# Reordering a two-layer hybrid decoder on one core: second memory keys and values in the routing, and the order around memory attention, experts, bias rows and differential attention

## The chip, the cores and the metric

The kernel runs on one core of one Trainium2 chip. The metric is the device time of one execution in microseconds (us), the median of several. A core has five engines with queues of their own: TensorE (PE; its weight loads are PEld), VectorE (DVE), ScalarE (ACT), GpSimd (POOL) and SyncE (SP), which here issues most DMAs. Each takes its instructions in order and waits on semaphores.

## The reference, cut to what matters

Two layers over 512 tokens of width 1024, all float32. Each layer adds to the stream `h` an output projection of two things side by side: a token mixer (768 columns) and a cross attention of 4 heads into a memory of 256 rows (256 columns). Then a mixture of 16 experts (4 groups of 4, two experts a token).

```python
for i in range(DEPTH):                       # 2 layers
    hn = rmsnorm(h, norm_mix_g[i])
    kv = mem_n @ w_mem_kv[i]                 # memory keys and values
    if i % 2 == 0:                           # gated linear recurrence, 8 blocks of 96
        tok = rglru_mixer(*split(hn @ w_in_a), ...)
    else:                                    # 6 heads, two softmaxes each, causal, T5 bias
        o = (p[0] - lam * p[1]) @ v          # s = q k^T * scale + bias, p = softmax(s)
        tok = rmsnorm(o, subln_g) * (1.0 - lambda_init)
    mo = memory_attention(q_mem, kv[:, :, 0], kv[:, :, 1])
    h = h + concatenate([tok, mo]) @ w_out[i]
    h = h + hier_moe(rmsnorm(h, norm_ffn_g[i]), ...)
return rmsnorm(h, final_norm_g)
```

## The kernel before, in words

There is a function for each engine, in which the stages stand in order; `build` holds them all, and the order of the work is the order of the calls at the end of each engine's function. Big products are made in three passes of a fast float format: an operand is split into a high part (ScalarE copies it, `high`, L701, `high_cat`, L706, `up_high_part`, L678) and a low part (whole minus high: GpSimd's `low`, L494, and `low_cat`, L499; VectorE's and GpSimd's `up_low_part`, L1072 and L537), and TensorE adds high x high, high x low and low x high.

**Weights.** All weights but the experts' come as units of 1 MB through a ring of three slots (`load_unit`, L375): unit n is loaded when `unit_used` has reached n - 2, its high and low parts stand in slots of their own. Units 0 and 1 are the first memory keys and values (used whole), 2 to 9 the recurrence's inputs, 10 the memory queries, 11 to 14 the output projection (`OUTA`), from 15 on (`INB`) layer 1's input projections, then its memory queries and output projection (`OUTB`). The second memory keys and values (`KV1`) are the last two units, and are not in the ring: SP loads them early into the expert weights' buffer `expw` (L397). Expert weights come in three slots, of which slot 2 is ring slots 0 and 1; its first use waits for `unit_used` (L417), and SP holds everything behind this wait in order.

**Recurrence** (`recurrence`, L1561 on TensorE, L759 on ScalarE, L1108 on VectorE). Eight chunks: input product, gates of the chunk before, gelu product, and behind the chunks 2 to 5 a job of the second memory keys and values each (`second_kv`, L1555: eight products of 256 columns), stored by ScalarE (L737) beside the attention's buffers and copied to their place later (`second_kv`, L740).

**Memory attention** (L1617, L806, L1172). Eight steps of two heads: scores, maximum (VectorE), exponentials (ScalarE), weights (VectorE, L1187), turn (TensorE), copy, values, result. When three or more results are in, ScalarE makes the high parts of pairs of the concatenation and GpSimd the low ones (`low_cat`). In layer 0 ScalarE copies unit 13 ahead of it (`high(OUTA + 2)`, L986), and GpSimd makes the low parts of units 12 and 13 (L582). **Output** (L1673): eight chunks of 128 rows; the first four go pair by pair, then all tiles with the last four.

**Routing** (L1717, L1197): from 20 logits a token VectorE finds groups and experts in many small operations, TensorE counts (L1720), VectorE makes one-hot rows (L1258) and TensorE finds each slot's tokens (`slot_tokens`, L1725). GpSimd then gathers expert 0's rows.

**Experts** (`experts_pe`, L1755): for each expert 24 products up (L1770), turn of the next expert's rows, product down of the last one (L1773, banks 6 and 7), turn of its hidden rows. GpSimd scatters the results; when all are written SP loads them back, and VectorE adds them to `h` (`combine`, L1355). An overflow of an expert over 128 rows has a loop of its own, whose count is zero in this execution. **Behind the experts of layer 0**: lambda and bias rows (`lambda_and_bias`, L1363; `relative_bias`, L1820 and L716: six products, copies and DMAs), then `overflow`, then the norm ahead of layer 1 (`norm(3, ...)`), whose last low rows VectorE makes (L1057), and GpSimd's low parts of units 16 and 17 (L593).

**Differential attention** (L1859, L850, L1375; GpSimd L601). 24 steps: four blocks of 128 queries from the last to the first, so with 512, 384, 256 and 128 keys, six heads each; the scores `E` have three buffers. ScalarE scales the far scores (L859). VectorE:

```python
# scores(i)
last = dve.scalar_tensor_tensor(E[i % 3][:, :, far:nk], S[:, :, far:nk], DH ** -0.5, bias..., ALU.mult, ALU.add)  # L1387
link(dve.tensor_reduce(mx[:, s, :], E[i % 3][:, :, 0:nk], AXX, ALU.max))                                           # L1391
dve.tensor_scalar(nmx[:, s, :], mx[:, s, :], -1.0, None, ALU.mult).then_inc(d_nmx, 1)                              # L1392
# weights(i - 1)
link(dve.reciprocal(rec[:, i % 4, :], rsum[:, s, :]))                                                              # L1401
link(dve.scalar_tensor_tensor(ratio, ..., neglam, ..., ALU.mult, ALU.mult))                                        # L1402
dve.scalar_tensor_tensor(e[:, 0, 0:nk], e[:, 1, 0:nk], ratio, e[:, 0, 0:nk], ALU.mult, ALU.add).then_inc(d_p, 1)   # L1403
```

After each block `subnorm` (L1162) norms six heads: squares, sum and multiplication on VectorE, the power -0.5 on GpSimd (L603).

## Time and profile before

| | |
|---|---|
| median of 3 runs (lowest, highest) | 1009.59 us (1007.98, 1009.69) |
| the profiled execution: its time, its span | 1013.28 us, 1011.2 us |
| mean granted TensorE clock | 0.901 of full speed |
| PE busy | 837.6 us (83%) |
| DVE, ACT, POOL busy | 465.9, 475.8, 388.2 us |
| chain that ended last | PE 68%, DVE 11%, DMA 7%, ACT 5%, POOL 4%, issue 4% |

The span runs from the first to the last instruction; the execution's own time has 2.1 us more around it. Times inside are counted from the start of the span. In order of time: norms and first memory keys and values until 45 us, recurrence and memory queries to 176, memory attention to 210, output and router logits to 270, routing to 286, experts to 459, combining and norm to 501, projections to 622, differential attention to 703, memory attention to 733, output, routing and experts to 981, the end. A row "engine, busy" counts a matmul until its modelled end; "[x <- y]" behind a row is idle time of the engine ahead of it, and what ended it.

### The profile page before, as it was taken

The numbers are of one execution on the slowest core, as the hardware profiler recorded it, in microseconds if no ns is written. First come the engines' busy times: TensorE is split into PE (matmuls) and PEld (weight loads), VectorE is DVE, ScalarE is ACT, GpSimd is POOL, SyncE is SP. The second block draws the span as 40 slices with busy tenths as digits, with TensorE's granted clock in tenths as the row PEclk, the third lists the DMA queues.
The fourth block names the chain that finished last, engine by engine and source line by source line (L and its number), as shares of the span: only waits on it lengthen the run. The fifth ranks groups of instructions, "written<-read, shape, count | busy, mean of one in ns | idle before, by whom it ended". The sixth has DMA issues, their size and how long they took to land.

```text
span 1011.2 us, 10365 instructions
## 1 busy us (share of the span) xinstructions
PE 837.6 (83%) x3928; PEld 609.9 (60%) x3928; DVE 465.9 (46%) x721; ACT 475.8 (47%) x696; POOL 388.2 (38%) x187
## 2 busy tenths in 40 slices
PE   4899999599659999993499999776799389999970
PEld 3666666277447676761377896544478367676740
DVE  1658567614445554433500005887613545554416
ACT  4445566633235565644313225765622146666621
POOL 2510022514045767543623440022332145767532
PEclk9899999699869999996599999875799779999995
DMA  7331225110738999967125222000010749999826
GB/s 281 112 138 61 89 68 212 50 64 0 264 126 300 344 365 354 374 233 273 31 84 208 84 84 83 1 1 1 1 63 5 298 165 348 346 376 361 318 91 249
DMA packets 35666, 174.57 MB, mean 173 GB/s; under 512 B 8320, under 2 KB 10016, under 8 KB 19360
## 3 DMA queue, kind: packets, MB, share of 16 engines
q1 hardware_dynamic: 23600, 152.10, 40.3%
q0 software_dynamic: 9984, 19.13, 5.4%
q10 hardware_dynamic: 2032, 2.67, 0.8%
q8 instruction: 32, 0.52, 0.2%
q14 instruction: 18, 0.15, 0.0%
HBM read 164.82 MB, written 24.25 MB: 187 GB/s over the span
## 4 chain that ended last, share of the span: by engine, by line
PE 68%; DVE 11%; DMA 7%; ACT 5%; issue 4%; POOL 4%; SPq 0%; DVEq 0%; POOLq 0%; PEldq 0%; ACTq 0%
PE ps L1484 35%; PE ps L1770 18%; PE ps L1682 7%; DMA ring<-in_units 4%; PE ps L1732 3%; POOL ring_low L496 2%; DMA arena<-expert_rows 1%; DVE small L1391 1%; PE ps L1497 1%; DVE expw L1187 1%; ACT ring_high L704 1%; DMA xs_all<-xs_rows,small 1%; PE ps L1636 1%; DVE h L1359 1%; POOL hnT_low L508 1%
## 5 line engine op out<-in xcount | busy, mean ns | idle before, releaser
L496 POOL TENSOR_TENSOR ring_low<-ring,ring_high 128x2048 fp32r<-128x2048 f32 (+1 forms) x22 | 99.3, 4518 | 110.0 <-ACT ring_high L704 109.9
L1484 PE MATMUL ps<-expw,memT 128*128 128x512 f32 (+1 forms) x288 | 122.7, 570 | 3.2 <-ACT arena L936 2.9
L1484 PE MATMUL ps<-expw_low,ring_high 128*96 128x512 f32 (+1 forms) x256 | 105.8, 413 | 10.7 <-issue 8.1
L1484 PE MATMUL ps<-hnT_low,ring_high 128*96 128x512 f32 (+1 forms) x256 | 101.0, 394 | 0.0
L1484 PE MATMUL ps<-expw_low,ring_low 128*96 128x512 f32 (+1 forms) x256 | 100.9, 394 | 0.0
L704 ACT ACTIVATE ring_high<-ring 128x2048 fp32r<-128x2048 f32 (+1 forms) x27 | 48.1, 1784 | 91.6 <-DMA ring<-in_units 90.3
L1770 PE MATMUL ps<-ring_high,arena_low 128*128 128x512 f32 x240 | 81.7, 409 | 2.8 <-DVE arena_low L1289 2.8
L1484 PEld LDWEIGHTS ps<-expw,memT 128*128 128x128 f32 x288 | 52.2, 190 | 51.2 <-issue 50.4
L540 POOL TENSOR_TENSOR expw_low<-expw,arena_low 128x2048 fp32r<-128x2048 f32 x12 | 61.8, 5153 | 37.7 <-ACT arena_low L684 37.7
L1770 PE MATMUL ps<-expw_low,arena_low 128*128 128x512 f32 x176 | 71.6, 407 | 0.0
L1770 PE MATMUL ps<-arena_low 128*128 128x512 f32 x192 | 65.6, 414 | 4.7 <-DVE arena_low L1289 4.7
L1075 DVE TENSOR_TENSOR expw_low<-expw,arena_low 128x2048 fp32r<-128x2048 f32 x12 | 33.0, 2747 | 74.2 <-ACT arena_low L684 74.2
L1484 PEld LDWEIGHTS ps<-expw_low,ring_high 128*96 128x96 f32 (+1 forms) x256 | 45.3, 177 | 30.3 <-issue 15.4
L540 POOL TENSOR_TENSOR ring_low<-ring,ring_low 128x2048 fp32r<-128x2048 f32 x10 | 48.7, 4870 | 36.5 <-ACT ring_low L684 36.5
L540 POOL TENSOR_TENSOR expw_low<-expw,ring_high 128x2048 fp32r<-128x2048 f32 x10 | 48.6, 4858 | 32.1 <-ACT ring_high L684 32.1
L1387 DVE SCALAR_TENSOR_TENSOR expw<-ps,memT 128x512 f32<-128x512 f32 (+1 forms) x16 | 9.9, 618 | 109.7 <-PE ps L1867 109.7
L1770 PEld LDWEIGHTS ps<-ring_high,arena_low 128*128 128x128 f32 x240 | 46.7, 195 | 13.0 <-DVE arena_low L1289 3.3
L1484 PEld LDWEIGHTS ps<-hnT_low,ring_high 128*96 128x96 f32 (+1 forms) x256 | 45.3, 177 | 15.0 <-issue 2.1
L1484 PEld LDWEIGHTS ps<-expw_low,ring_low 128*96 128x96 f32 (+1 forms) x256 | 45.2, 177 | 14.2
L920 ACT ACTIVATE arena_low<-ps 128x1024 fp32r<-128x1024 f32 x32 | 32.8, 1024 | 44.3 <-PE ps L1732 44.3
L521 POOL TENSOR_TENSOR small<-small 128x1 f32<-128x1 f32 x22 | 16.0, 732 | 96.9 <-DVE small L1080 96.9
L1289 DVE TENSOR_TENSOR arena_low<-ps,arena_low 128x1024 fp32r<-128x1024 f32 x32 | 39.2, 1225 | 29.3 <-ACT arena_low L920 29.3
(249 smaller groups left out, 1876.5 us busy)
## 6 DMA issues: line engine op xcount, KB each, us to landing
expw<-in_experts SPq DMA_DIRECT2D x76, 1024.0 KB, 9.6
ring<-in_units SPq DMA_DIRECT2D x29, 1024.0 KB, 4.8
ring<-in_experts SPq DMA_DIRECT2D x20, 1024.0 KB, 9.7
arena<-expert_rows SPq DMA_DIRECT2D x16, 512.0 KB, 7.4
xs_rows<-arena SPq DMA_DIRECT2D x8, 512.0 KB, 11.8
h<-in_x SPq DMA_DIRECT2D x4, 512.0 KB, 10.4
expw<-in_units SPq DMA_DIRECT2D x2, 1024.0 KB, 7.8
out<-xs_all SPq DMA_DIRECT2D x4, 512.0 KB, 2.6
```

Of the source, the lines that this page charges most:

```text
L496: pool.tensor_tensor(part(ring_lo, n), part(ring, n), part(ring_hi, n).bitcast(F32), ALU.subtract).then_inc(unit_lo, 1)
L508: pool.tensor_tensor(hn_lo[:, :, cols], hnT[:, :, cols], hn_hi[:, :, cols].bitcast(F32), ALU.subtract).then_inc(rows_lo, 1)
L521: pool.tensor_tensor(rstd[:, t:t + 1], msq[:, t:t + 1], mhalf[:, 0:1], ALU.pow).then_inc(n_rs, 1)
L540: pool.tensor_tensor(up_lo[e % SLOTS][1], up_raw[e % SLOTS][1], up_hi[e % SLOTS][1].bitcast(F32), ALU.subtract).then_inc(up_low[1], 1)
L704: act.activation(part(ring_hi, n), part(ring, n), ACT.Copy).then_inc(unit_hi, 1)
L920: act.activation(xgT_hi, ps[:, 0:2, :].rearrange("p b (k t) -> p (b k) t", k=KC // 2), ACT.Copy).then_inc(x_hi, 1)
L1075: dve.tensor_tensor(up_lo[e % SLOTS][0], up_raw[e % SLOTS][0], up_hi[e % SLOTS][0].bitcast(F32), ALU.subtract).then_inc(up_low[0], 1)
L1289: dve.tensor_tensor(xgT_lo, ps[:, 0:2, :].rearrange("p b (k t) -> p (b k) t", k=KC // 2), xgT_hi.bitcast(F32), ALU.subtract).then_inc(x_lo, 1)
L1484: ins = mm(dst, lhsT, rhs, start=(k == 0), stop=(k == len(pairs) - 1))
L1682: ins = mm(bank(2 * t + b), lhsT, rhs, start=(j == 0 and k == 0), stop=(j == chunks - 1 and k == 2))
L1732: ins = nc.tensor.transpose(ps[:, k // 4, (k % 4) * P:(k % 4 + 1) * P], xg[s][:, k * P:(k + 1) * P], ident[:, :])
L1770: ins = mm(bank(4 + e % 2), lhsT, rhs, start=(n == 0), stop=(n == len(pairs) - 1))
```

## The change

What it does, part by part: (1) `KV1` becomes ring units 15 and 16, and the later units move up by two; the four jobs are made in layer 0's routing and stored straight where they are used, and ScalarE's copies go. SP's waits on the old place go too. (2) In memory attention ScalarE copies unit 13 after the last pair but one, GpSimd makes the low part of unit 12 and of one pair of the concatenation, and of the last two output units only behind the attention; VectorE makes the low parts of the other three pairs behind it (`low_cats`). So in both layers. (3) The bias products go into the last six expert steps of layer 0, with bank 3, the lambda sums into step 8; the last expert's down product uses banks 0 and 1, in both layers. (4) GpSimd makes the low parts of the first three projection units of layer 1 right behind the experts; ScalarE copies two of them ahead of the overflow. (5) In the differential attention GpSimd takes the weights and the block's last multiplication, `E` and `rsum` get four buffers, `Osb` two; the maximum is negated as it is made; TensorE's turn, values and block turn and ScalarE's copies come one step later.

```diff
-INB = OUTA + 4
+KV1 = OUTA + 4
+INB = KV1 + 2
...
-    return n - 2
+    return n - 2 if n < KV1 else n - 4
... SP
-            for j in range(2):
-                sp.dma_start(kv1_w[j], units[KV1 + j, :, :]).then_inc(kv1_in, 16)
             for n in range(INA + RING, OUTA + 2):
                 load_unit(n)
-            sp.wait_ge(job_mm, 8)
             load_up(0, 0)
...
-            load_unit(OUTA + 3)
+            for n in range(OUTA + 3, INB):
+                load_unit(n)
...
-                if L == 0:
-                    sp.wait_ge(act_link, RB + 2)
... GpSimd
-            for n in range(OUTA + 1, INB):
-                low(n)
-                if n == OUTA + 2:
-                    for j in range(CAT_PAIRS):
-                        low_cat(0, j)
+            low(OUTA + 1)
+            low_cat(0)
+            pool.wait_ge(m_oev, MS)
+            low(OUTA + 2)
+            low(OUTA + 3)
             up_low_part(0, 0)
             powers(2)
             expert_rows(0)
-            low(INB)
+            for n in range(INB, INB + RING):
+                low(n)
             overflow_rows(0)
             powers(3)
-            low(INB + 1)
-            low(INB + 2)
...
+            def subnorm(b):
                 pool.wait_ge(d_ms, b + 1)
+                if b >= 1:
+                    pool.wait_ge(d_ot, 2 * b)
                 pool.tensor_tensor(orstd, ossq, mhalf[:, 0:HEADS], ALU.pow).then_inc(d_rs, 1)
+                pool.wait_ge(d_rs, b + 1)
+                pool.tensor_tensor(On, Osb[b % 2], orstd.unsqueeze(2).to_broadcast([P, HEADS, P]), ALU.mult).then_inc(d_on, 1)
+            def weights(i):
+                b, hd = STEPS[i]
+                nk, e = (b + 1) * P, E[i % 4]
+                pool.wait_ge(d_rec, i + 1)
+                pool.tensor_tensor(ratio[:, 0:1], rec[:, i % 4, 1:2], rsum[:, i % 4, 0:1], ALU.mult).then_inc(d_ratio, 1)
+                pool.wait_ge(d_ratio, i + 1)
+                pool.tensor_scalar(e[:, 1, 0:nk], e[:, 1, 0:nk], ratio[:, 0:1], neglam, ALU.mult, ALU.mult).then_inc(d_scaled, 1)
+                pool.wait_ge(d_scaled, i + 1)
+                pool.tensor_tensor(e[:, 0, 0:nk], e[:, 0, 0:nk], e[:, 1, 0:nk], ALU.add).then_inc(d_p, 1)
+            for i in range(len(STEPS)):
+                weights(i)
+                if i % HEADS == 3 and i > HEADS:
+                    subnorm(i // HEADS - 1)
+                if i == 3 * HEADS + 2:
+                    low(OUTB + 1)
... ScalarE, routing and experts
                 act.activation(rg_e, rg_e, ACT.Exp).then_inc(r_pexp, 1)
+                if L == 0:
+                    second_kv_job(0)
...
+                if L == 0:
+                    for j in range(1, 4):
+                        second_kv_job(j)
...
+                    if L == 0 and e >= BIAS_STEP:
+                        relative_bias(e - BIAS_STEP)
... VectorE
+            def low_cats(L):
+                for j in range(1, CAT_PAIRS):
+                    pair = slice(2 * j, 2 * j + 2)
+                    dve.wait_ge(cat_high, j + 1 + CAT_PAIRS * L)
+                    dve.tensor_tensor(cat_lo[:, pair, :], cat[:, pair, :], cat_hi[:, pair, :].bitcast(F32), ALU.subtract
+                                      ).then_inc(cat_lows, 1)
...
-                    link(dve.tensor_reduce(mx[:, s, :], E[i % 3][:, :, 0:nk], AXX, ALU.max))
-                    dve.tensor_scalar(nmx[:, s, :], mx[:, s, :], -1.0, None, ALU.mult).then_inc(d_nmx, 1)
+                    dve.tensor_reduce(nmx[:, s, :], E[i % 4][:, :, 0:nk], AXX, ALU.max, negate=True).then_inc(d_nmx, 1)
...
-                    link(dve.reciprocal(rec[:, i % 4, :], rsum[:, s, :]))
-                    link(dve.scalar_tensor_tensor(ratio, rec[:, i % 4, 1:2], neglam, rsum[:, s, 0:1], ALU.mult, ALU.mult))
-                    dve.scalar_tensor_tensor(e[:, 0, 0:nk], e[:, 1, 0:nk], ratio, e[:, 0, 0:nk],
-                                             ALU.mult, ALU.add).then_inc(d_p, 1)
+                    dve.reciprocal(rec[:, i % 4, :], rsum[:, i % 4, :]).then_inc(d_rec, 1)
... TensorE
-                    if 2 <= c < 6:
-                        second_kv(c - 2)
...
+                if L == 0:
+                    second_kv(0)
                 pe.wait_ge(r_sel, 1 + L)
...
+                if L == 0:
+                    second_kv(1)
                 for e in range(AHEAD):
                     slot_tokens(L, e, 2 * e)
+                if L == 0:
+                    second_kv(2)
+                    second_kv(3)
+                    pe.wait_ge(job_ev, jobs[0])
...
-                    if e >= 1:
+                    if 1 <= e < NE - 1:
                         pe.wait_ge(e_yev, e + NE * L)
...
-                    down_tile(e % 2).then_inc(e_down, 1)
+                    down_tile(e % 2, 6 if e < NE - 1 else 0).then_inc(e_down, 1)
...
+                    if L == 0 and e >= BIAS_STEP:
+                        relative_bias(e - BIAS_STEP)
...
-                    if i >= 2:
-                        values(i - 2)
-                    if 1 <= i <= n:
-                        turn(i - 1)
+                    if i >= 3:
+                        values(i - 3)
+                    if 2 <= i <= n + 1:
+                        turn(i - 2)
```

## Rows read from the trace of the kernel before

**Rows 1.** Windows: us, busy and instructions of each engine, PEclk, DMA share, GB/s.
```profile
63.80:77.10 13.30, 13.00 (x54) 8.32 (x53) 7.32 (x11) 8.57 (x11) 0.00 (x0) 1.00 0.23 80
93.90:110.50 16.60, 16.45 (x69) 11.34 (x68) 10.21 (x15) 9.42 (x13) 1.05 (x2) 1.00 0.23 76
276.00:286.00 10.00, 1.78 (x25) 1.30 (x26) 6.40 (x21) 0.00 (x0) 4.03 (x4) 0.50 0.51 173
623.87:703.36 79.49, 55.92 (x278) 37.22 (x274) 67.98 (x147) 51.60 (x152) 13.11 (x5) 0.75 0.03 12
```

**Rows 2.** Chain of waits in the experts of layer 0: start us, us, what.
```profile
290.15 7.88 PE ps L1770 x24
...
313.40 5.50 PE ps L1770 x24
```

**Rows 3.** Chain of waits from the recurrence into the first memory attention.
```profile
82.96 9.22 PE ps L1484 x40
...
176.31 5.04 DMA ring<-in_units
...
185.85 4.71 DVE expw L1187
```

**Rows 4.** Timeline of TensorE: first rows turned for the experts, last product down.
```profile
285.81 1.97 PE L1732 MATMUL ps<-ident,xs_all 128*128 128x128 f32 x8 [2.25 <-DMA xs_all<-xs_rows,small]
...
455.15 3.67 PE L1484 MATMUL ps<-expw,memT 128*128 128x512 f32 x8 [1.43 <-ACT arena L936]
```

**Rows 5.** Timeline of VectorE in the first memory attention.
```profile
185.65 0.17 DVE L1185 RECIPROCAL small<-small 128x2 f32<-128x2 f32 x1 [2.51 <-ACT expw L813]
...
191.25 0.69 DVE L1187 TENSOR_TENSOR expw<-expw,small 128x512 f32<-128x512 f32 x1
...
199.95 2.06 DVE L1187 TENSOR_TENSOR expw<-expw,small 128x512 f32<-128x512 f32 x1
```

**Rows 6.** Timeline of GpSimd there.
```profile
181.02 8.97 POOL L496 TENSOR_TENSOR ring_low<-ring,ring_high 128x2048 fp32r<-128x2048 f32 x2
```

**Rows 7.** Groups by line: out<-in, count | busy us, mean ns | idle before, releaser.
```profile
L508 POOL TENSOR_TENSOR hnT_low<-hnT,expw_low 128x1024 fp32r<-128x1024 f32 x4 | 9.4, 2354 | 4.9 <-ACT expw_low L690 4.9
...
L1827 PE MATMUL ps<-hnT 32*128 32x384 f32 x12 | 6.3, 647 | 0.1
...
L603 POOL TENSOR_TENSOR small<-small 128x6 f32<-128x6 f32 x4 | 5.3, 1330 | 78.3 <-DVE small L1168 78.3
...
L597 POOL TENSOR_SCALAR_AFFINE_SELECT memT<-memT 128x1536 f32<-128x1536 f32 x1 | 1.5, 1502 | 0.0
```

**Rows 8.** Timelines of VectorE and GpSimd between the layers.
```profile
476.49 1.28 DVE L1360 SCALAR_TENSOR_TENSOR h<-arena,small,h 128x1024 f32<-128x1024 f32 x1
...
494.22 6.83 DVE L1057 TENSOR_TENSOR hnT_low<-hnT,expw_low 128x1024 fp32r<-128x1024 f32 x2
...
494.50 10.97 POOL L496 TENSOR_TENSOR ring_low<-ring,ring_high 128x2048 fp32r<-128x2048 f32 x2
```

**Rows 9.** Windows of one step of differential attention each, 512, 384, 256, 128 keys.
```profile
630.21:633.38 3.17, 2.82 (x16) 1.69 (x16) 3.03 (x7) 2.96 (x9) 0.00 (x0) 1.00 0.00 0
642.24:645.02 2.78, 2.44 (x15) 1.35 (x13) 2.64 (x7) 2.53 (x8) 0.00 (x0) 1.00 0.00 0
660.84:663.21 2.37, 1.68 (x14) 1.14 (x13) 2.23 (x8) 2.37 (x10) 0.00 (x0) 1.00 0.00 0
690.61:692.32 1.71, 0.76 (x2) 0.50 (x2) 1.57 (x7) 0.96 (x4) 0.00 (x0) 0.50 0.00 0
```

**Rows 10.** Line 1403, VectorE's weights: ns min/median/max, first and last start, forms.
```profile
L1403 DVE SCALAR_TENSOR_TENSOR expw<-expw,small x16: 351/551/754, 615.3 to 699.4; 128x512 f32<-128x512 f32 x4, 128x384 f32<-128x384 f32 x4, 128x256 f32<-128x256 f32 x4, 128x128 f32<-128x128 f32 x4
```

**Rows 11.** Timelines of GpSimd and VectorE in the differential attention, 256 keys.
```profile
674.66 4.60 POOL L496 TENSOR_TENSOR ring_low<-ring,ring_high 128x2048 fp32r<-128x2048 f32 x1 [5.52 <-ACT ring_high L704]
...
674.80 0.68 DVE L1387 SCALAR_TENSOR_TENSOR xs_all<-ps,memT 128x512 f32<-128x512 f32 x1
...
676.24 3.05 DVE L1392 TENSOR_SCALAR small<-small 128x2 f32<-128x2 f32 x1
```

180 lines of the change are left out of this document (91 added, 89 removed).

## The prediction, made before the changed kernel ran

> **What bounds the kernel now.** I read the page first, then the windows by stage, the chain of waits, and the timelines of the places the diff touches. TensorE is the busiest engine, but stages differ. In the recurrence it is never idle: a channel chunk takes 13.3 us, and 16.6 us where a job of the second memory keys and values (below: a KV job) is queued behind it [rows 1]. The expert loops are TensorE's too: passes of 5.50 us follow one another with small gaps [rows 2]. In the differential attention VectorE is busy 68.0 of 79.5 us, TensorE 55.9, ScalarE 51.6, GpSimd 13.1 [rows 1], so VectorE sets the step. Memory attention is a chain through four engines in which nothing is full. In the routing TensorE has 1.78 us of work in 10 us, at a granted clock of 0.50, the 1.2 GHz level [rows 1].
>
> The profiled execution is 1013.28 us, 3.7 above the median of three runs, 1009.59. I sum against the profiled execution and take the difference off the median.
>
> **KV jobs leave the recurrence.** Each costs 16.6 - 13.3 = 3.3 us; four give **-13.3**. Cover for the elementwise chain shrinks with it: in a 16.6 us chunk VectorE is busy 10.2 and ScalarE 9.4, which still fits 13.3, as the first row, without a job, shows (13.0 TensorE of 13.3) [rows 1]. Bound: from -10 (the chain is late once or twice) to -13.3. Their 2 MB also leave the loads; nothing waited for those.
>
> **KV jobs enter the routing.** One goes ahead of the wait for the selection, one ahead of the one-hot products, two ahead of the first expert. A job takes some 3.4 us at full clock (a chain piece of 9.22 is one job and a projection, run together [rows 3]). The first two fill waits, perhaps 0.5 us is left over. The last two are 7 us, of which 2.25 are the wait for the gathered rows [rows 4]: 5 us late. Back comes clock: TensorE is no longer idle before the first expert, whose turn took 1.97 and whose pass 7.88 us at low clock, against 5.50 for a pass at the high level [rows 2, 4]; 2.4 us and about 1 us on the turn. Half a time one stretch of low clock will still fall into the jobs, about 1 us. The next expert's turn and the storing of its rows (some 3 us) stay. **+2.5** with the lost backlog. Expert 2's two loads now wait until the ring slots of both KV units are free, some 27 us later; they are needed two expert steps on, so I cost them at nothing; their cover is these steps, some 20 us. Bounds: 0 (clock stays high throughout) to +13 (all jobs at half clock, where each would take 7 us).
>
> **First memory attention.** ScalarE used to wait 5.04 us for ring unit 13 and copy it before the first softmax [rows 3]; the copy moves to the sixth step. The first weights on VectorE, 0.69 us elsewhere, took 4.71 [rows 3, 5]: they stood behind GpSimd's two low parts, 8.97 us from 181.0 to 190.0 [rows 6]. Now one low part of these runs there, to 185.5, so the weights end about 186.2 instead of 190.5: **-4.3**. Three later weights took up to 2.06 us because GpSimd made low parts of the concatenation [rows 5]; three of the four pairs go to VectorE after the attention, where the output product's first two pairs hide them. Of at most 4 us of stretch about 2 were on the path and a good part goes; the copy added to ScalarE costs some 1 us of it back: -1.1. Together **-5.4**, bounds -2 to -8. GpSimd's unit 13 now starts behind the whole attention, but TensorE needs it with unit 14, two pairs of 11 us later, and unit 14's load, copy and low part set that already: 0.
>
> **Experts of layer 0.** Six bias products move from behind the last expert into the last six steps. The twelve records average 647 ns, mostly at low clock [rows 7]; in warm TensorE a product (two records) is about 0.5 us. The loop is TensorE's, so **+2.8**; bounds 0 to +6. ScalarE gets a copy and a DMA issue a step, which fit its idle time. The last down product goes to free banks and drops the 1.43 us wait for ScalarE's copy [rows 4], of which I leave 0.5 for the wait for the hidden rows: -0.95 in each layer, **-1.9**.
>
> **Between the layers.** VectorE's last two low parts took 6.83 us beside GpSimd's 10.97 [rows 8]; alone they would be under 3. The low parts of the second and third projection unit, made there so far, now go right after the last scatter: that gives 4. But three low parts of 4.6 us now meet VectorE's four combining operations, which read two SBUF tiles each. If the two engines take turns, 13.8 + 4 x 1.3 = 19 us pass from the scatter to the second combined tile, about 2.8 us later than its old end at 477.8 [rows 8]. The six writes of bias rows no longer share the DMA engines with the combined rows' loads. Sum **-1.5**, bounds -6 to +4.
>
> **Differential attention.** A step at 512, 384, 256, 128 keys takes 3.17, 2.78, 2.37, 1.71 us, VectorE nearly full; there are six of each [rows 9]. VectorE keeps the score operation, the maximum and the reciprocal: at 512 keys 3.17 less the weights' 0.75, the ratio and the separate negation, 2.17; similarly 1.9, 1.6, 1.1 (the weights take 754 ns at most, 351 at least [rows 10]). ScalarE is next with 2.96 and 2.53 us at the wide steps [rows 9]; by its kinds of instruction I take 1.7 and 1.35 for the narrow. GpSimd gets three operations a step, which no row of it shows. Its two-input operations take 4.60 us for 2048 [rows 11] and 2.354 for 1024 elements [rows 7], so about 1.28 for 512, 0.2 of it fixed. A one-input one takes 1.502 for 1536 [rows 7]. So the ratio costs 0.2, the scaling 0.6 or, as a two-input one, 1.3, the sum 1.28, and two hand-overs 0.2: 2.3 us at 512 keys, and 1.9, 1.5, 1.1; upper ends 3.3, 2.7, 2.15, 1.6. I take the lower, as the one-input row is nearest to a scaling. With three block ends (power 1.33 [rows 7] and a multiplication of 768, 1.8) and one low part of 4.6 GpSimd comes to 41 + 9.7 + 4.6 = 55 us, a little above ScalarE's 51.6. VectorE reached 68.0/79.5 = 0.855; 55/0.855 = 64.5, with the extra lag at the end 65. **-14.5**. Upper end: 58.5 + 14 = 73 us of GpSimd, stage 75 to 77, -3; lower end: ScalarE's 51.6 and six of filling, -21.
>
> This rests on VectorE's three remaining operations running beside GpSimd. At 674.66 a low part of 4.60 us starts on GpSimd; a score operation that reads PSUM and one SBUF tile starts 0.14 later and takes its usual 0.68, while a negation of two elements then takes 3.05 [rows 11]; a reciprocal took 0.17 inside the long low parts [rows 5]. The diff removes just the kinds that were held. The Trainium skill, page "Perfetto Trace Analysis", section "Optimizing Scalar/DVE Operations", warns that GpSimd and VectorE share an SBUF read port, so that moving work between them might not help. By that the stage would not be 65 but about 102 us, the slower rival below.
>
> **Second memory attention and output.** The same three stretched weights go but one; the block's final multiplication is slower on GpSimd, but no longer holds VectorE ahead of the next maximum: **-3**, bounds 0 to -5. Output as in layer 0: 0.
>
> **Sum:** -13.3 + 2.5 - 5.4 + 2.8 - 1.9 - 1.5 - 14.5 - 3 = **-34.3**: 979.0 for the profiled execution, 975.3 against the median.
>
> **Rivals.** (a) *GpSimd and VectorE take turns in the differential attention.* VectorE's 2.17 and GpSimd's 2.3 and so on add: 6 x (4.5 + 3.8 + 3.1 + 2.2) = 82, block ends 3 x 5.3, low part 4.6: 102 us against 79.5, so +22.5 in place of -14.5: 1012, **slower**. It decides once the stage passes 79.5 + 19.8 = 99 us. For it: tiny operations held for 3.05 us. Against: the score operation of 0.68 in the same rows. 3%. (b) *GpSimd becomes the bound*, its scaling as dear as two inputs: -3 in place of -14.5, 986.5. Nothing excludes it but one row of another operation. 15%. (c) *The KV jobs run at low clock* and hold the first expert: +13 in place of +2.5, 986. For it: the clock is 0.50 throughout the routing now; against: it is so because TensorE is idle there. 12%. (d) *The clean case*: ScalarE bounds the differential attention and the KV jobs hide: 967. 8%. (e) *The KV removal does nothing*, because the elementwise chain takes 16.6 us anyway: 988. Against: the chunk of 13.3. 2%.
>
> **How the numbers follow.** The forecast has 60%; its own spread is some 5 us either way. The low end, 966, takes in (d); the high end, 989, takes in (b) and (c) and leaves out (a) and their sums. 0.2% (2 us) is about what a measurement of this kernel can tell from no change. Only (a) gives a time at or above that: faster 0.96, same 0.01, slower 0.03.
>
> **What would show it.** Chunks of the recurrence all at 13.3 us; two KV jobs of 3.5 us, not 7, ahead of the first expert, and its pass near 5.5; no wait for a ring load before the first softmax and first weights by 186 less the 13 us gained; a bias product of about 0.5 us in each of the last six expert steps; in the differential attention GpSimd at 80% or more, its three operations 2.3 us at 512 keys, VectorE's score operations unstretched, the stage at 65 us. The forecast is wrong if that stage is over 72 us, if VectorE's maximum or reciprocal is held by GpSimd, or if the first expert starts over 8 us late.

## The result, and the profile of the changed kernel

The changed kernel takes 998.84 us (median of four runs, 997.31 to 1001.62), the kernel before on the same chip 1009.64: a ratio of 0.989, 95% interval 0.986 to 0.992. It is faster by 10.8 us, not by 34.3, and lies above the predicted range. The profiled execution took 1001.62 us, with a span of 999.9 at a mean clock of 0.913; before it was 1013.28, 1011.2 and 0.901. Both lie above their medians, by 2.8 and 3.6 us.

The first step is a table of stages. The cuts are starts of TensorE's operations in the timelines of the two profiles; the columns add up to the spans.

| from, to | before | changed | difference |
|---|---|---|---|
| first gates, first memory scores (recurrence) | 118.4 | 113.9 | -4.5 |
| to the output product (first memory attention) | 30.4 | 27.2 | -3.2 |
| to the third expert's pass (output product, routing) | 102.4 | 108.5 | +6.1 |
| to the last expert's pass | 131.2 | 136.3 | +5.1 |
| to the first differential scores | 164.3 | 160.5 | -3.8 |
| to the first memory scores (differential attention) | 94.7 | 86.0 | -8.7 |
| to the output product (second memory attention) | 30.3 | 27.2 | -3.1 |
| to the third expert's pass | 101.9 | 102.3 | +0.4 |
| to the last expert's pass | 131.2 | 131.2 | 0.0 |
| ahead of the first gates and behind the last pass | 106.4 | 106.8 | +0.4 |

In windows (columns as in [rows 1]) there are a chunk of the recurrence, the end of the routing, the differential attention in the cut of [rows 1] (79.49 us there), and two steps, at 384 and at 512 keys:

```profile
93.24:107.67 14.43, 14.13 (x59) 9.11 (x58) 10.56 (x15) 8.95 (x12) 1.05 (x2) 1.00 0.26 87
276.00:286.00 10.00, 8.96 (x36) 7.03 (x35) 0.00 (x0) 0.77 (x2) 1.99 (x2) 0.83 0.25 84
623.32:694.15 70.83, 49.48 (x279) 34.38 (x278) 43.49 (x76) 49.93 (x152) 52.09 (x76) 0.82 0.03 14
639.50:642.10 2.60, 2.41 (x18) 1.66 (x16) 1.72 (x3) 2.52 (x8) 1.85 (x3) 1.00 0.00 0
625.25:628.00 2.75, 1.78 (x8) 0.95 (x9) 1.96 (x5) 2.70 (x7) 2.38 (x4) 0.93 0.05 21
```

VectorE's loop in the recurrence has a period of 14.43 us, more than the 13.3 us of a chunk without a KV job. TensorE looks full in that window (14.13 of 14.43), but it works there on 59 instructions where a chunk has 54 [rows 1]: it is running ahead. The two steps of the differential attention shown belong to ScalarE now (2.52 of 2.60, 2.70 of 2.75), and over the whole stage no engine is full.

**Recurrence.** The timelines of VectorE and of ScalarE over one period (brackets: idle time before, and what ended it):

```profile
106.00 1.76 DVE L1180 TENSOR_TENSOR ring_low<-ring,ring_high 128x1536 fp32r<-128x1536 f32 x1 [3.48 <-ACT ring_high L721]
107.67 0.68 DVE L1161 SCALAR_TENSOR_TENSOR arena<-arena,ps 96x512 f32<-96x512 f32 x1
...
116.25 0.68 DVE L1155 SCALAR_TENSOR_TENSOR xs_all<-xs_all,arena 96x512 f32<-96x512 f32 x1
120.42 1.76 DVE L1180 TENSOR_TENSOR ring_low<-ring,ring_high 128x1536 fp32r<-128x1536 f32 x1 [3.48 <-ACT ring_high L721]
```
```profile
116.36 0.63 ACT L795 ACTIVATE arena<-arena 96x512 f32<-96x512 f32 x1 [5.38 <-DVE arena L1154]
117.01 1.28 ACT L797 ACT_TABLE_LOAD   x1
118.31 0.63 ACT L797 ACTIVATE arena<-arena 96x512 f32<-96x512 f32 x1
118.84 1.47 ACT L721 ACTIVATE ring_high<-ring 128x1536 fp32r<-128x1536 f32 x1
```

From the scan's start VectorE works to 116.93; ScalarE answers with a tanh, a table load, a square root and a unit's high part; VectorE waits 3.48 us for that copy, makes the low part, and only then begins the next scan. VectorE is idle for a quarter of the loop, ScalarE for over a third, and the loop is still full. TensorE, at 13.3 us a chunk, ran ahead until its lead was used up: its gates start every 13.29 us until 128.43, then at 143.70 and 158.57. Two GpSimd low parts also stretched the three convolution operations of the last two chunks, 2.31 us elsewhere, to 6.87 and 6.47. First VectorE and GpSimd at the earlier place, then TensorE's waits for the convolution (sum, times, longest):

```profile
136.78 6.87 DVE L1139 SCALAR_TENSOR_TENSOR arena<-arena,vec 96x512 f32<-96x512 f32 x3
```
```profile
136.89 4.64 POOL L493 TENSOR_TENSOR ring_low<-ring,ring_high 128x2048 fp32r<-128x2048 f32 x1
```
```profile
PE ps L1614 <- DVE arena L1139: 9.1, 2, 7.4
```

**First memory attention.** Against [rows 3, 5, 6] the wait ahead of the first softmax is gone, one low part stands beside the first weights, and one of the concatenation's beside a later one (1.83 us, at 188.18):

```profile
178.30 3.03 DVE L1207 TENSOR_TENSOR expw<-expw,small 128x512 f32<-128x512 f32 x1
```
```profile
176.26 4.51 POOL L493 TENSOR_TENSOR ring_low<-ring,ring_high 128x2048 fp32r<-128x2048 f32 x1
```

**Routing.** The chain of waits, where [rows 2] had 290.15 for the first pass:

```profile
275.15 5.51 PE ps L1512 x20
...
281.21 3.71 PE ps L1512 x16
...
285.38 1.11 PE ps L1768 x8
...
288.84 7.34 PE ps L1806 x24
...
311.55 3.45 PE ps L1806 x15
```

The third and fourth KV job hold the first expert's turn to 285.38. The rows were issued at 272.92 and land 4.8 us later by the list of DMA issues (its median), about 277.7.

**Experts of layer 0.** A bias product and the pass behind it:

```profile
424.75 0.84 PE ps L1865 x2
425.59 5.71 PE ps L1806 x24
```

**Between the layers** GpSimd's three low parts now hold the first combining operation, 1.28 us in [rows 8]:

```profile
471.61 7.24 DVE L1390 SCALAR_TENSOR_TENSOR h<-arena,small,h 128x1024 f32<-128x1024 f32 x1 [16.35 <-DMA arena<-expert_rows]
```
```profile
464.35 13.41 POOL L493 TENSOR_TENSOR ring_low<-ring,ring_high 128x2048 fp32r<-128x2048 f32 x3
```

**Differential attention.** GpSimd's ratio, scaling and sum at 512 keys, as priced; and the longest stall of the stage, 8.59 us between two score operations (675.24 and 683.83), on VectorE and GpSimd:

```profile
625.41 0.19 POOL L609 TENSOR_TENSOR small<-small 128x1 f32<-128x1 f32 x1 [8.84 <-DVE small L1431]
625.71 0.77 POOL L611 TENSOR_SCALAR expw<-expw,small 128x512 f32<-128x512 f32 x1
626.56 1.27 POOL L613 TENSOR_TENSOR expw<-expw 128x512 f32<-128x512 f32 x1
...
679.38 4.50 POOL L493 TENSOR_TENSOR ring_low<-ring,ring_high 128x2048 fp32r<-128x2048 f32 x1
```
```profile
679.59 4.33 DVE L1190 TENSOR_SCALAR small<-small 128x6 f32<-128x6 f32 x1
```

Scaling and adding to six numbers, 0.17 us elsewhere, ends when GpSimd's low part does.

### The profile page after: what moved, and what is told of

It reads as the page before. It is cut to its first block, busy times and chain, and to the rows that moved or that the text cites. A ratio compares the mean times of both kernels' runs of the same rounds, so it can differ in the third digit from the quotient of the medians.

```text
span 999.9 us, 10377 instructions
## 1 busy us (share of the span) xinstructions
PE 833.0 (83%) x3928; PEld 605.3 (61%) x3928; DVE 452.6 (45%) x651; ACT 471.7 (47%) x694; POOL 417.9 (42%) x257
## 4 chain that ended last, share of the span: by engine, by line
PE 61%; DVE 13%; ACT 9%; DMA 6%; POOL 5%; issue 5%; SPq 1%; DVEq 0%; POOLq 0%; ACTq 0%; PEldq 0%
PE ps L1512 28%; PE ps L1806 18%; PE ps L1707 7%; DMA ring<-in_units 4%; PE ps L1768 3%; POOL ring_low L493 2%; ACT ring_high L721 2%; DVE arena L1139 2%; DMA arena<-expert_rows 1%; DVE h L1390 1%; PE ps L1525 1%; ACT L797 1%; DVE arena L1166 1%; PE ps L1662 1%; POOL hnT_low L505 1%
## 5 line engine op out<-in xcount | busy, mean ns | idle before, releaser
L493 POOL TENSOR_TENSOR ring_low<-ring,ring_high 128x2048 fp32r<-128x2048 f32 (+1 forms) x22 | 97.3, 4428 | 120.9 <-ACT ring_high L721 96.5
L1512 PE MATMUL ps<-expw,memT 128*128 128x512 f32 x256 | 115.3, 593 | 0.6 <-ACT memT L947 0.6
L1512 PEld LDWEIGHTS ps<-expw,memT 128*128 128x128 f32 x256 | 46.3, 190 | 47.4 <-issue 47.2
L1512 PEld LDWEIGHTS ps<-expw_low,ring_high 128*96 128x96 f32 (+1 forms) x256 | 45.3, 177 | 29.3 <-issue 14.5
L1419 DVE SCALAR_TENSOR_TENSOR expw<-ps,memT 128x512 f32<-128x512 f32 (+1 forms) x12 | 7.7, 643 | 118.0 <-PE ps L1905 113.1
L526 POOL DMA_INDIRECT xs_all<-xs_rows,small x32 | 36.0, 1125 | 42.4 <-DVE small L1293 37.0
## 6 DMA issues: line engine op xcount, KB each, us to landing
h<-in_x SPq DMA_DIRECT2D x4, 512.0 KB, 10.2
```

What stands on the lines that cost most here:

```text
L493: pool.tensor_tensor(part(ring_lo, n), part(ring, n), part(ring_hi, n).bitcast(F32), ALU.subtract).then_inc(unit_lo, 1)
L526: pool.indirect_dma_start(xg[e % NT], None, xs_d, bass.IndirectOffsetOnAxis(ap=idxi[:, e:e + 1], axis=0), bounds_check=T - 1, oob_is_err=F ...
L1512: ins = mm(dst, lhsT, rhs, start=(k == 0), stop=(k == len(pairs) - 1))
```

## The experiments

All runs, with the stages that they are about (cuts as above; stages from one profiled execution each, times are medians). Where the code of a stage is the same, the profiles of these runs differ by up to 2.2 us in the recurrence, 2.9 in output and routing and 1.9 in the differential attention (86.0 to 87.9 in six of them); the expert loop repeats within 0.1. The kernel before, run beside each group of experiments, had medians from 1008.2 to 1009.6 us, so between groups a difference of time of 1 or 2 us means nothing.

| run | time, us | ratio to before | recurrence | output, routing | experts | differential |
|---|---|---|---|---|---|---|
| before | 1009.64 | | 118.4 | 102.4 | 131.2 | 94.7 |
| changed | 998.84 | 0.989 (0.986-0.992) | 113.9 | 108.5 | 136.3 | 86.0 |
| e1 | 993.35 | 0.984 (0.983-0.986) | 106.7 | 111.4 | 136.3 | 87.9 |
| e2 | 990.44 | 0.982 (0.980-0.984) | 102.5 | 111.2 | 136.3 | 87.8 |
| e3 | 992.85 | 0.985 (0.983-0.987) | 112.3 | 102.6 | 136.3 | 86.3 |
| e4 | 994.13 | 0.986 (0.984-0.987) | 114.3 | 102.8 | 136.3 | 87.9 |
| e5 | 995.18 | 0.986 (0.982-0.991) | 114.3 | 109.2 | 131.2 | 87.9 |
| e6 | 995.49 | 0.986 (0.981-0.991) | 113.8 | 108.8 | 136.3 | 83.0 |
| e7 | 999.20 | 0.991 (0.987-0.994) | 112.5 | 108.8 | 136.3 | 85.7 |
| e8 | 1005.33 | 0.996 (0.994-0.999) | 112.4 | 108.7 | 136.3 | 94.4 |
| e9 | 976.45 | 0.967 (0.965-0.969) | 102.4 | 102.7 | 131.2 | 83.1 |
| e10 | 1001.17 | 0.992 (0.990-0.995) | 112.4 | 109.7 | 136.3 | 85.9 |
| e11 | 1004.67 | 0.996 (0.994-0.997) | 114.3 | 108.8 | 136.3 | 89.3 |
| e12 | 1009.55 | 1.001 (0.999-1.003) | 118.5 | 100.1 | 131.2 | 94.0 |
| e13 | 997.45 | 0.987 (0.984-0.991) | 112.3 | 111.2 | 136.3 | 82.5 |
| e14 | 976.35 | 0.967 (0.964-0.970) | 102.5 | 104.7 | 131.2 | 81.1 |
| e15 | 996.98 | 0.987 (0.983-0.991) | 112.3 | 109.3 | 136.3 | 81.4 |
| e16 | 1003.03 | 0.993 (0.990-0.996) | 114.4 | 109.7 | 136.3 | 89.5 |
| e17 | 971.64 | 0.961 (0.957-0.964) | 102.5 | 102.4 | 131.2 | 78.0 |

### The recurrence: e1, e2, e12

```
-                    if INA + RING + c < QMA:
-                        n = INA + RING + c
+                    n = INA + RING + c - 1
+                    if c >= 1 and n < QMA:
```

> Changed kernel with one edit: in the recurrence VectorE makes each weight unit's low part behind the decay of the next step, not behind the copy of the high part of its own step. Theory (the elementwise loop of VectorE and ScalarE, 14.43 us a chunk, holds TensorE, whose chunk is 13.3, because the low part waits for ScalarE's copy and the next scan stands behind it): the loop falls below 13.3 us, VectorE's wait of about 3.5 us ahead of the low part goes, and the memory queries start about 5 us earlier than 161.9; the two GpSimd low parts of 4.6 us beside the convolutions still cost something; time about 994 against 998.8. Rival 1 (only the two GpSimd low parts beside the convolutions hold the gates of chunks 6 and 7): no change, 998.8. Rival 2 (the chunks without a KV job are limited by something else than either): no change here and in the next run.

The stage lost 7.2 us and the kernel 5.5. VectorE's low part fills a gap that was there, and the scan follows with no wait:

```profile
108.96 1.76 DVE L1180 TENSOR_TENSOR ring_low<-ring,ring_high 128x1536 fp32r<-128x1536 f32 x1
110.64 0.68 DVE L1161 SCALAR_TENSOR_TENSOR arena<-arena,ps 96x512 f32<-96x512 f32 x1
```

For e2 also:

```
-    return INA + RING <= n < QMA
+    return INA + RING <= n <= OUTA
...
-                if c == RB - 3:
-                    low(QMA)
-                if c == RB - 2:
-                    low(OUTA)
```

> The edit of the run before, and VectorE makes also the low parts of units 10 and 11, which GpSimd made beside the convolutions of chunks 6 and 7 (6.9 and 6.5 us instead of 2.3). Theory: all chunks at 13.3 us, gates of chunk 7 no longer late, memory queries about 10 us earlier than 161.9, time about 989. Rival 1 (only these two low parts cost): the same 989, but with nothing gained by the run before. Rival 2 (neither): 998.8.

Another 4.2 us of the stage and 2.9 of the time. The convolutions take 2.31 us again, gates follow each other at 13.29 us up to chunk 6, and both named costs are shown.

> The kernel before, KV jobs in the recurrence, with the one edit that VectorE makes the units' low parts behind the decay of the next step. In the changed kernel this edit gave 5.5 us. Theory (with a KV job a chunk takes TensorE 16.6 us, more than the loop of VectorE and ScalarE, 14.4, so this loop bound nothing before): within 1 us of the kernel before, gates of chunk 7 at 163.3 still. Rival (the loop took 16.6 us in the kernel before, and was its bound): 5 us faster or more.

No change, as expected: behind a 16.6 us chunk the loop bound nothing. So the KV jobs' removal uncovered it.

### The KV jobs in the routing: e3, e4

```
                 for e in range(AHEAD):
                     slot_tokens(L, e, 2 * e)
+                    if L == 0 and e in (1, 3):
+                        second_kv(2 + e // 2)
                 if L == 0:
-                    second_kv(2)
-                    second_kv(3)
...
-                kind(bank(first[j % 2])[:, 0:MEM], 2 - j % 2, whole_unit(n), j % 2)
+                kind(bank(first[j % 2])[:, 0:MEM], (2, 1, 2, 2)[j], whole_unit(n), j % 2)
```

> Changed kernel with one edit: the third KV job stands behind the first pair of one-hot products and the fourth behind the second pair, instead of both behind the third pair, and the fourth no longer waits for the storing of the third. Theory (the last two jobs, 5.5 at half clock and 3.7 us and a wait of 0.5, hold the first expert some 7.8 us past the landing of its rows): both end about 5 us earlier, the first expert's turn starts at about 280.5 instead of 285.4, time about 994.5. Rival (what holds the first expert is the gathered rows, which would come later with the second pair's index): turn at 285 still, 998.8.

```profile
268.30 3.70 PE L1512 MATMUL ps<-ring,memT 128*128 128x256 f32 x16
...
272.04 3.70 PE L1512 MATMUL ps<-ring,memT 128*128 128x256 f32 x16
...
276.21 1.09 PE L1768 MATMUL ps<-ident,xs_all 128*128 128x128 f32 x8
```

The stage is back at 102.6. The gain is a little more than expected, as the third job no longer falls into a stretch of low clock (3.70 us against 5.39 in the changed kernel).

For e4 `second_kv` keeps only the wait for its unit and the release of the slot, `second_kv_job` nothing.

> Changed kernel without the second memory keys and values: the four KV jobs and their storing are left out (their loads stay), so the second memory attention reads the first one's keys and values. Theory (the jobs cost 6.2 us in the routing, net of the clock they bring): from the start of the output product to the third expert's pass 102.7 us as in the kernel before, instead of 108.7; time about 993. Rival (the jobs fill waits and the delay comes from loads and slots): under 2 us gained, 997 or more.

102.8 us with no KV job at all: in the spread form (102.6) the four jobs cost nothing that can be seen within the 2.9 us by which this stage varies.

### The bias products: e5

```
-                    if L == 0 and e >= BIAS_STEP:
-                        relative_bias(e - BIAS_STEP)
                 down(NE - 1)
...
+            for hd in range(HEADS):
+                relative_bias(hd)
             pe.wait_ge(b_ev, HEADS)
```

> Changed kernel with the six bias products back behind the last expert's down product (into two banks in turn), ScalarE's copies and issues behind its copies of the projection units. Theory (a product costs TensorE 0.84 us and 0.17 us at the start of the next pass, six of them 5.1 us, and nothing pays for it between the layers): third to last pass of layer 0 back to 131.2 from 136.3 us, time about 994. Rival (the early products pay between the layers, where the bias rows' writes and ScalarE's copies stood ahead of the norm): that stretch grows by the same 4 to 5 us, time 998.8.

The passes are back at 131.2, and the time fell by 3.7 us. The stretch from the last pass to the first differential scores is 162.0 us; it is 162.0 to 163.8 in the four runs with this edit (e5, e9, e14, e17) and 160.4 to 162.0 in the others of the changed kernel. So of 5.1 us perhaps 1 to 2 are paid back between the layers, though the two ranges touch: the theory holds, not in full.

### The differential attention: e6 to e8, e10, e11

In e6 VectorE makes the ratio and one two-input operation for the weights, as before:

```
-                    dve.reciprocal(rec[:, i % 4, :], rsum[:, i % 4, :]).then_inc(d_rec, 1)
+                    link(dve.reciprocal(rec[:, i % 4, :], rsum[:, i % 4, :]))
+                    link(dve.scalar_tensor_tensor(ratio[:, 0:1], ...))
+                    dve.scalar_tensor_tensor(e[:, 0, 0:nk], e[:, 1, 0:nk], ratio[:, 0:1], e[:, 0, 0:nk],
+                                             ALU.mult, ALU.add).then_inc(d_p, 1)
```

> Changed kernel with the ratio and the weighted sum of the differential attention back on VectorE as in the kernel before (one operation of two inputs in place of GpSimd's scaling and sum); the fused negation, the fourth buffer, the longer lag and GpSimd's block ends stay. From the first scores of the differential to the first of the memory attention: before 94.7, changed 86.0 us. Theory (the negation of 24 steps and the block ends' multiplications had freed VectorE already, the move of the weights is worth about half): 90 us, time about 1003. Rival (the move is all of it): 94.7, time 1007.5. Rival (VectorE was not the bound any more once relieved of the small operations): 86, 998.8.

All three theories fell. With the weights back on VectorE the stage is *shorter*, by 3.0 us against the changed kernel's profile and up to 4.9 against others with the same code; e9, with the same edit, repeats it (83.1). The times alone would not show it, as their intervals overlap. Windows of e6, the whole stage and a step at 384 and at 512 keys:

```profile
624.86:692.66 67.80, 50.54 (x279) 35.39 (x279) 59.59 (x122) 50.37 (x152) 13.09 (x7) 0.80 0.03 14
642.01:644.58 2.57, 2.38 (x18) 1.62 (x16) 2.46 (x6) 2.54 (x8) 0.00 (x0) 1.00 0.00 0
627.84:630.80 2.96, 2.06 (x16) 1.66 (x16) 2.85 (x6) 2.57 (x7) 0.00 (x0) 1.00 0.00 0
```

At 384 keys ScalarE has 2.54 us and VectorE 2.46 with all its weights. Taking the weights away leaves ScalarE's step, and it is 2.60. At 512 keys VectorE sets 2.96, and without the weights ScalarE sets 2.75, so little was to be had there either. Where the 3.0 us are lost is shown under e13 to e16.

e7 takes one line from GpSimd's loop, and VectorE makes the same difference at `i == 2 * HEADS + 5`:

```
-                if i == 3 * HEADS + 2:
-                    low(OUTB + 1)
```

> Changed kernel with the low part of the second output unit, 4.5 us of GpSimd in the 128-key steps, made by VectorE one block earlier. Theory (GpSimd's queue is the bound in the narrow steps, and a 4.2 us stretch of the chain stands under this low part): differential attention 86.0 to 82, time about 995. Rival (ScalarE, 51 of 73 us busy and without a gap in the 384-key steps, is the bound throughout): 86, 998.8.

No gain, though not by the rival's reason alone: the stall only moved. Beside VectorE's low part (2.58 us) GpSimd's power took 3.39 instead of 1.33:

```profile
665.49 3.39 POOL L606 TENSOR_TENSOR small<-small 128x6 f32<-128x6 f32 x1
```
```profile
665.09 2.58 DVE L1448 TENSOR_TENSOR ring_low<-ring,ring_high 128x2048 fp32r<-128x2048 f32 x1
```

In e8 VectorE runs `scaled(b)`, the waits and the multiplication, which leave GpSimd:

```
+                    if i % HEADS == 4 and i > HEADS:
+                        scaled(i // HEADS - 1)
```

> Changed kernel with the block ends' multiplication of 768 elements, 1.47 us of GpSimd three times and once in the memory attention, back on VectorE, one step behind the squares. Theory (a block end of 2.8 us on GpSimd stands on the chain of waits three times): differential attention 86.0 to about 83, memory attention of layer 1 0.5 us shorter, time about 995.5. Rival 1 (ScalarE is the bound): 998.8. Rival 2 (the multiplication reads SBUF and is held beside GpSimd, and with it the next maximum): 1 to 3 us slower, 1001.

Slower by 6.5 us, and the stage by 8.4: rival 2's direction, and far more than its size. VectorE waited three times for GpSimd's power ahead of the multiplication, 9.2 us in all. e10 is e6 with the same edit:

> The changed kernel with the weights of the differential attention on VectorE, and the block ends' multiplication on VectorE as well, one step behind the squares; only the power stays on GpSimd. From first scores to first memory scores 83.0 us without the second edit. With the weights on GpSimd this edit cost 8.4 us. Theory (it cost so much because VectorE stood at the power, which GpSimd made behind the weights in its queue): here, with an empty GpSimd queue, it costs only its own duration and the power's, about 1 to 1.5 us a block, stage 86 to 87, time 999. Rival (the block end on VectorE costs the same whatever GpSimd does): stage 91, time 1003.5.

There it costs 2.9 us of the stage (5.7 of the time), and VectorE's waits for the power are gone. So in e8 most of the price is the place of the power, behind the weights in GpSimd's queue with VectorE waiting at it.

e11 is e6 with the maximum as before:

```
-                    dve.tensor_reduce(nmx[:, s, :], ..., negate=True).then_inc(d_nmx, 1)
+                    link(dve.tensor_reduce(mx[:, s, :], ...))
+                    dve.tensor_scalar(nmx[:, s, :], mx[:, s, :], -1.0, None, ALU.mult).then_inc(d_nmx, 1)
```

> The changed kernel with the weights of the differential attention on VectorE, and the maximum's negation as an operation of its own, as before the change. Steps at 512, 384, 256 and 128 keys are 2.97, 2.56, 2.19 and 1.50 us with the fused one, 3.17, 2.77, 2.37 and 1.71 in the kernel before. Theory (VectorE sets the step, and the fused negation is the whole of the 0.2 us): steps back at the values of before, stage 83.0 to 87.5, time 1000. Rival (the fourth buffer and the longer lag make up the 0.2): steps and stage unchanged, 995.5.

Steps of 3.16, 2.77, 2.38 and 1.71 us again, stage 89.3. The fused negation is worth 6.3 us of the stage. What is left of the -8.7: 94.7 to 89.3, -5.4, is the buffers, the lag and the block ends together, which no run takes apart; -6.3 the negation; +3.0 the weights on GpSimd. Each is a difference of single profiles, good to some 2 us.

### Why GpSimd's share doesn't pay: e13, e15, e16

The traces tell in which steps it is lost. In microseconds from TensorE's first turn of a block to its first of the next (in the last block to its last turn), by keys:

| | 512 | 384 | 256 | 128 |
|---|---|---|---|---|
| changed | 20.2 | 17.5 | 15.1 | 16.2 |
| e1, e5: same code here | 20.1 | 17.5 | 17.5 | 15.7 |
| e6, weights on VectorE | 19.5 | 18.4 | 17.6 | 10.5 |
| e7, low part on VectorE | 20.1 | 17.5 | 19.1 | 12.0 |

Against e6, GpSimd's share gains 1 to 3 us in the blocks of 384 and 256 keys together and loses 5 to 6 in the last, the block of the 8.59 us stall. It isn't the clock: in the last block this was 0.69 in the changed kernel and 0.58 in e6.

e13 leaves out GpSimd's scaling:

```
-                pool.tensor_scalar(e[:, 1, 0:nk], ..., ratio[:, 0:1], neglam, ALU.mult, ALU.mult).then_inc(d_scaled, 1)
-                pool.wait_ge(d_scaled, i + 1)
```

> Changed kernel with GpSimd's scaling of the second map left out (the sum adds it unscaled, so the differential attention's weights are others). First scores to first memory scores 86.0 us in the changed kernel. GpSimd's part of a step is shorter by 0.85, 0.75, 0.63 and 0.53 us, 24 steps 16.6 us. Theory (the way through GpSimd is on the path of many steps, as TensorE's next scores stand behind the transpose that waits for it): stage 86 to 78, time about 991. Rival (ScalarE's queue bounds the stage): 86, time 998.8, at most 2 us less from the block ends.

16.6 us less in GpSimd's queue gave 3.5 us of the stage, between theory and rival: the wide steps kept their 2.60 us, which is ScalarE's.

In e15 `subnorm(b)` only counts up `d_on` for the first three blocks.

> Changed kernel with GpSimd's power and multiplication of the first three block ends of the differential attention left out (TensorE transposes what lies there; the squares and their mean stay). First scores to first memory scores 86.0 us in the changed kernel, 82.5 with the scaling left out. Theory (in the 512- and 384-key steps ScalarE sets 2.6 us and more whatever GpSimd does, in the narrow ones a block end of 2.85 us in GpSimd's queue holds the next weights, TensorE's transpose and the scores behind it, some 2 to 3 us each time): stage 86 to 79, time about 992. Rival (ScalarE bounds all steps): stage 85 to 86, time 998 to 999.

4.6 us, of which 1.6 in a step of the first block ahead of any block end. These belong to the clock: from 627.3 to 631.6 it was 0.60 in the changed kernel, and at the same place of e15 1.00. So the block ends cost about 3 us in all, not 2 to 3 each. The 8.59 us stall stayed.

e16 moves one line from VectorE to GpSimd, ahead of the power:

```
-                dve.tensor_scalar(ossq, ossq, 1.0 / P, EPS, ALU.mult, ALU.add).then_inc(d_ms, 1)
+                pool.tensor_scalar(ossq, ossq, 1.0 / P, EPS, ALU.mult, ALU.add).then_inc(d_mean, 1)
```

> Changed kernel with the block ends' scaling and offset of the mean square, six numbers, on GpSimd ahead of its power instead of on VectorE behind the reduction. On VectorE the three in the differential attention took 0.90, 0.17 and 4.33 us. Theory (VectorE's small operation is held while GpSimd works, at worst for a whole low part of 4.5 us, and everything stands behind it): the 8.6 us stall falls to 4.5, the stage from 86.0 to about 82, time about 995. Rival (the step behind it waits for GpSimd's low part through its weights anyway): 86, 998.8.

The stall named fell from 8.59 to 4.23 us, yet the kernel became 4.2 us slower. The intervals overlap (0.986 to 0.992 and 0.990 to 0.996), and the profile with the stage of 89.5 is the execution of 1006.88 us, 3.9 above the median; that the edit did not help is clear. Its trace shows a new stall a block earlier: TensorE's transpose waited for GpSimd's sum, the clock was 0.50 from 658 to 662, and the scores queued behind it held VectorE for 5.38 us. That it came because VectorE was free earlier and met GpSimd's backlog is my reading, and no run tests it. TensorE, VectorE and the window:

```profile
657.88 0.90 PE L1917 MATMUL ps<-ident,xs_all 128*128 128x128 f32 x3 [2.32 <-POOL xs_all L616]
```
```profile
661.26 0.69 DVE L1421 SCALAR_TENSOR_TENSOR xs_all<-ps,memT 128x512 f32<-128x512 f32 x1 [5.38 <-PE ps L1907]
```
```profile
658.00:662.00 4.00, 4.00 (x17) 3.02 (x18) 0.70 (x2) 1.72 (x6) 3.08 (x5) 0.50 0.00 0
```

### Together: e9, e14, e17

> Changed kernel with five edits together: VectorE's low parts behind the decay of the next step, units 10 and 11 on VectorE, the KV jobs spread between the one-hot pairs, the bias products behind the experts, and the weights of the differential attention back on VectorE (scaling and sum as one operation). If the four costs found so far are separate, their gains add: 8.4 + 6.0 + 3.7 + 3.4 = 21.5 us from 998.8, 977. Rival (they overlap, as the clock or a shared wait gives part of each back): 983 to 988.

976.45, 22.4 us less than the changed kernel where 21.5 was the sum of the parts: the four gains are separate and add up. e14 gives GpSimd only the steps with odd `i`, and TensorE waits for the engine that made the step:

```
-                    pe.wait_ge(d_p, i + 1)
+                    pe.wait_ge((d_pv, d_p)[i % 2], i // 2 + 1)
```

> The five edits of the combined kernel, but with every second step's weights on GpSimd instead of all on VectorE. Theory (VectorE, which sets 2.97 us at 512 keys with all weights and 1.9 with none, averages 2.5, and GpSimd has two steps' time for each of its own): stage 83.1 to 78, time about 971.5 against 976.45. Rival (each GpSimd step still holds TensorE's queue, and VectorE's two-input operation is stretched beside GpSimd's): 83 or more, 976 to 979.

The stage lost 2.0 us, about what it varies by, and the time nothing: by the time the rival. In its longest stall a ratio of one number on VectorE stood beside GpSimd's low part:

```profile
656.69 3.37 DVE L1437 SCALAR_TENSOR_TENSOR small<-small 128x1 f32<-128x1 f32 x1
```
```profile
655.53 4.51 POOL L494 TENSOR_TENSOR ring_low<-ring,ring_high 128x2048 fp32r<-128x2048 f32 x1
```

e17 is e14 with the edits of e16 and e7, the latter's at `i == 3 * HEADS + 1`:

> The kernel with every second step's weights on GpSimd (976.35, stage 81.1), with the mean square's small operation on GpSimd, and the second output unit's low part on VectorE in the fourth block. There a ratio of one number on VectorE took 3.38 us beside GpSimd's low part, in a stall of 7.9 us. Theory (with no long GpSimd operation left in the stage, VectorE's small ones are not held): stage 81.1 to 78, time about 973. Rival (the low part on VectorE takes its 2.3 us and holds a GpSimd operation as long, as in the run before with that edit): stage 80 to 81, 975.5.

78.0 us for the stage and 971.64 us for the kernel, 3.9% under the kernel before and 27 us under the changed one. The 3 us of the stage come from the last block, 14.0 us in e14 and 11.0 here. Alone the two added edits had given nothing (e7) and cost 4.2 us (e16); which of them pays here, no run tells. Of its six runs one was at 966.53, the highest at 974.24.

## Why the prediction was wrong, step by step

Against the forecast the recurrence lacks 8.8 us, the differential attention 5.8, the routing 3.6, the bias products 3.3 and the first memory attention 2.2. The stretch between the layers gave some 2 us more than forecast. Experiments stand behind the first four; the accounts of memory attention and of the stretch between the layers rest on timelines alone.

**KV jobs leave the recurrence: -13.3 forecast, -4.5 measured.** This step failed most: "VectorE is busy 10.2 and ScalarE 9.4, which still fits 13.3". It compares each engine's busy time with the chunk. The two work in turns, and their loop is 14.4 us long. The chunk of 13.3 us [rows 1] that I took as proof was an early one, in which TensorE still had its lead. The lower bound of -10 took "late once or twice" for the worst. Also missed: GpSimd's two low parts beside the last convolutions. On the trace before they held the convolution's first operation, 0.54 us elsewhere, for 1.75 and 4.45 us, and TensorE waited only 0.8 us for it. e2 takes 11.4 us more from the stage; rival (e) stays refuted by e12.

**KV jobs enter the routing: +2.5 forecast, +6.1 measured.** The places were right, the sum was off in two terms. The last two jobs and the waits behind each took 10.1 us (275.26 to 285.38), not 7: a job is 3.7 us at full clock, not 3.4, and the first of the two, mostly at low clock, took 5.4; 7.7 were past the landing, not 5. The clock gave back 0.9 on the turn, where 1 was forecast, but 0.5 on the first pass (7.34 against 7.88), where 2.4 was. This lies between the forecast and rival (c). The first expert was 6.6 us late, short of the 8 that I had named.

**First memory attention: -5.4 forecast, -3.2 measured,** within its bounds. The first weights ended at 181.3, 5.7 us behind the first scores (10.2 before): -4.5. Later waits took 1.3 back.

**Bias products: +2.8 forecast, +6.1 measured** (+5.1 up to the last pass, with five products; the sixth falls behind it). The step that failed is "a product (two records) is about 0.5 us": it takes 0.84 and its pass starts 0.17 slower. The upper bound of +6 was passed by a little.

**Last down products: -1.9 forecast;** the wait is gone in both layers, as said. **Between the layers: -1.5 forecast.** The cut holds -3.8, which includes one down product and the sixth bias product; without these two it is about -3.8. GpSimd did hold the combining operation, 7.24 us for 1.28, as worked out, and the new place of the low parts paid for more.

**Differential attention: -14.5 forecast, -8.7 measured.** GpSimd's three operations were priced well: 0.19, 0.77 and 1.27, and 2.37 us from ratio to ratio where 2.3 stood. What failed is "55/0.855 = 64.5", a sum of GpSimd's work over the stage, where the limit changes from step to step. My own rows had ScalarE at 2.96 and 2.53 us in the wide steps [rows 9], just where VectorE would be after the fused negation alone (e6: 2.96 and 2.57); there the move could bring hardly anything. In the free steps at 256 keys it brings something (2.17 us in e6, 1.83 and 1.38 in the changed kernel), and the last block, with its waits at the low part and the block end, takes more than that back: 16.2 us where e6 has 10.5. The sentence "the diff removes just the kinds that were held" was wrong too: the mean square's operation on six numbers stayed on VectorE and took 4.33 us. Its own test, a maximum or reciprocal held by GpSimd, found neither.

The Trainium skill, page "SBUF — State Buffer", section "Who interferes with whom", lists which VectorE operations take the ports shared with GpSimd: `tensor_scalar` can, and any with two SBUF inputs, but not `tensor_reduce`. By that rule the trace agrees: a `tensor_scalar` was held for 4.33 us and, in e14, a two-input operation for 3.37, and the reductions (0.95 us for the maximum at 384 keys, before and after) were not.

**Second memory attention: -3 forecast, -3.1 measured.** Output product and experts of layer 1 stayed, as forecast.

**Rivals.** (b), GpSimd as the bound, gave -3 for the stage (by its own terms 986.8, not 986.5); it is busy 52 of 71 us and was not, outside the last block. (a) came true only for the operations named above. The chance of 0.96 for faster held; the range did not, since it added no case in which one of the two largest terms fails for want of a loop time. In the differential attention the sign came out right by another part than the one reckoned with: of its 8.7 us the fused negation gave 6.3, and the moved weights, on which the sum of 65 us stood, cost 3.0.

## What to carry to other kernels

Busy shares don't show what a stage becomes when its full engine is relieved: follow the loop of hand-overs through the engines' queues for one whole period, and take its length in steady state, not from the first chunks. Compare the next limit step by step, not as a sum over a stage. A filler operation goes where its engine waits anyway; put right behind the copy that it needs, and ahead of the critical work, it lengthens the loop by both.

## What the runs showed of the hardware

The size of an operation does not limit how long it can be held: on VectorE 0.17 us of work on six numbers took 4.33, beside 4.50 us of GpSimd, and GpSimd's power on six numbers 3.39 beside 2.58 of VectorE. Reductions, reciprocals and the score operation, which reads PSUM and one SBUF tile, kept their durations. A KV job of eight products (16 records) took 3.70 us at a granted clock of 1.00, the 2.4 GHz level (e3), and 5.39 at a mean of 0.68, where TensorE had waited for one-hot pairs and the clock stood at the 1.2 GHz level for a part of it.
